# Attention units of both heads, sample steps in shared PSUM banks, and cached K cast and transposed by DMA

### What is the reference?

```python
def _branch_inputs(x, pos, norm_g, w_in, ln_g, ln_b):
    z = _rms_norm(x, norm_g) @ w_in                       # 2048 -> 7168
    q, k, v, ga, u, vc, gb = jnp.split(z, SPLITS, axis=-1)
    q = _rope(q.reshape(hs), pos); k = _rope(k.reshape(hs), pos)   # 16 heads x 64
    u = jax.nn.gelu(u)
    vc = _layer_norm(jax.nn.gelu(vc), ln_g, ln_b)
    return q, k, v, ga, u, vc, gb

# prompt and sample attention: for every (window, dilation) of
# ((128, 1), (512, 4), (2048, 16)): keys at distances 0, d, 2d, .., window;
# the three softmaxes are merged, weighted by their denominators
# chunk branch: o_chunk = u * (masked_w_s @ vc + b_s), in chunks of 128 positions

def _output(o_attn, ga, o_chunk, gb, x, w_out):
    a = o_attn.reshape(B, T, D_ATTN) * jax.nn.silu(ga)
    c = o_chunk * jax.nn.silu(gb)
    return x + jnp.concatenate([a, c], axis=-1) @ w_out
# then one final _rms_norm
```

### What was edited?

- A unit now holds both heads of a pair: one weight load of K, 512 columns of scores of two heads. The accumulators of both heads take four PSUM banks and are copied out once per pair, by ScalarE and VectorE.
- The scores of a sample step take a turn in the two banks of the units; its outputs lie in the gate bank that is idle at that time. The gate bank is copied to SBUF by VectorE, and the gate's function is taken from the copy.
- Cached K is cast to bf16 into a DRAM scratch during the K and V projection (8 DMAs), and loaded from there with transposing DMAs (16). The transposes on TensorE and their copy go.
- The first projection tiles are in another order, with the second to fourth weight piece used later; gate weights, masks and the first cached V are requested from within the projection's list of events; the tables have 8 buffers, the stored V two.

```diff
 def tile_list():
-    out = [nat(n, 0) for n in range(4)] + [nat(n, 1) for n in range(4)]
-    out += [nat(n, p) for n in (4, 5) for p in (0, 1)]
-    out += [nat(n, 2) for n in range(6)]
-    out += [nat(n, p) for n in (6, 7) for p in (0, 1, 2)]
-    out += [nat(n, 3) for n in range(8)]
+    out = [nat(n, 0) for n in range(4)]
+    out += [t for n in range(4) for t in (nat(n + 4, 0), nat(n, 1))]
+    out += [t for n in range(4) for t in (nat(n, 2), nat(n + 4, 1))]
+    out += [nat(n, 2) for n in range(4, 8)] + [nat(n, 3) for n in range(8)]
 def order_p():
+        if FIRST_MID <= k and (k - FIRST_MID) % 9 == 0 and (k - FIRST_MID) // 9 < 8:
+            ev.append(('PC', (k - FIRST_MID) // 9))
+        if k == LAST_OF_P[7] + 4:
+            ev.append(('PG', 0))
+        if k == LAST_OF_P[8] + 1:
+            ev.append(('PG', 1))
+        if k == NT - 1:
+            ev.append(('PG', 2))
 def order_a():
     for u in range(160):
-        h, i = u // 10, u % 10
+        h, i = u // 20, u % 20
         ev.append(('QK', u))
+        if ns < 32 and u >= 4 + 4.65 * ns and ns - np_ < 2:
+            ev.append(('SQ', ns))
+        if np_ < ns and u >= su[np_] + 2 and 2 <= gpos % 16 <= 11:
+            ev.append(('SP', np_, gpos // 16))
...
+        def ps_slot(n):
+            return ps[:, (4 + n % 2) * 512:(5 + n % 2) * 512]
+        def sample_out(it):
+            c = (6 + (SP_TILE[it] + 1) % 2) * 512
+            return ps[:, c:c + 8], ps[:, c + 8:c + 16]
 def unit_scores(u):
-            i = u % 10
-            if i < 2:
-                return [(sl(8 * i + s, 128, 16), sl(8 * i + s, 64, 16), 64 * s, 64) for s in range(8)]
+            i = u % 20
+            if i < 4:
+                return [(sl(4 * i + s, 128, 16), sl(4 * i + s, 64, 16), 128 * s, 64) for s in range(4)]
...
 def tensor_program(E):
-                        ins = E.matmul(out=ps_unit(u)[:, c:c + nq], lhsT=KT[:, hp, kt], rhs=QZ[:, e, qs], start=True, stop=True)
+                        ins = E.matmul(out=ps_unit(u)[:, c:c + 2 * nq].rearrange("p (e q) -> p e q", e=2), lhsT=KT[:, hp, kt], rhs=QZ[hp % 2][:, :, qs], start=True, stop=True)
...
-                    for m in range(8):
-                        ins = E.transpose(out=pkt[:, m, :], in_=Kc[qi % 2][:, m, 128 * sub:128 * sub + 128], identity=ident)
-                    ins.then_inc(s_strs, 1)
 def vector_program(E):
-                    E.tensor_copy(out=KTc[it % 2], in_=pkt).then_inc(s_ktc, 1)
+                elif ev[0] == 'GE':
+                    E.tensor_copy(out=gc[:, 0:nt], in_=gbank(g)).then_inc(s_gx, 1)
...
+        def load_cache_kt(E, qi):
+            cs = slice(256 * (qi // 4), 256 * (qi // 4) + 256)
+            E.dma_start_transpose(out=KTq[qi % 2], in_=kscr[qi % 4, :, cs]).then_inc(s_kc[qi % 2], 16)
+        def cast_cache(E, b, part):
+            if part == 0:
+                E.dma_start(out=kscr[b, 0:512, :].rearrange("(r i) c -> r i c", r=4), in_=ck[b, 1536:2048, :].rearrange("(i r) c -> r i c", r=4)).then_inc(s_pck, 16)
+            else:
+                E.dma_start(out=kscr[b, 512:1024, :].rearrange("(r i) c -> r i c", r=4), in_=ck[b].rearrange("(i r) c -> r i c", r=16)[0:4]).then_inc(s_pck, 16)
 def gpsimd_program(E):
+                elif ev[0] == 'PC':
+                    cast_cache(E, ev[1] // 2, ev[1] % 2)
+                elif ev[0] == 'PG':
+                    ...
-            E.wait_ge(s_mixd, 9)
-            E.wait_ge(s_tm, len(MULS))
-            ...
 def sync_program(E):
-            for hp in range(8):
-                if hp == 0:
-                    E.wait_ge(s_vcn, 8)
-                else:
-                    E.wait_ge(s_pv, 20 * hp - 8)
-                ...
+            for ev in ORDERA:
+                if ev[0] == 'PV' and ev[1] < 140 and ev[1] % 20 in (3, 11, 19):
+                    E.wait_ge(s_pv, ev[1] + 1)
+                    load_v(E, ev[1] // 20 + 1, ev[1] % 20 // 8)
+                elif ev[0] == 'CL':
+                    E.wait_ge(s_qk, SLOT_OF['SQ', 2 * ev[1] - 3] + 1)
+                    load_cache_kt(E, ev[1])
```

More of the change, by code:

```diff
@@ L126, in order_p @@
         if p < 4:
-            while st['t'] <= b:
+            while st['t'] <= (min(b + 1, 7) if k < FIRST_MID and p == 0 else b):
                 build(st['t'])
[L129 to L134, removed]
             if k == FIRST_MID - 4:
@@ L138, in order_p @@
                 build(st['t'])
-        if k == 1:
+        if k == 2:
             ev.append(('W', 2))
-        if k == 5:
+        if k == 8:
             ev.append(('W', 3))
@@ L184, in order_a @@
 def order_a():
[L186 to L190, removed]
     chunks = [(g, j) for g in range(NG - 3) for j in range(16)]
-    ev, pos, gpos, late = [], 2, 0, []
+    ev, gpos, late, made = [], 0, [], 0
+    ns, np_, su = 0, 0, []
     for u in range(160):
-        h, i = u // 10, u % 10
+        h, i = u // 20, u % 20
+        if h < 7 and i == 10:
+            ev.append(('QZ', h + 1))
         ev.append(('QK', u))
+        if ns < 32 and u >= 4 + 4.65 * ns and ns - np_ < 2:
+            ev.append(('SQ', ns))
+            su.append(u)
+            ns += 1
+        if made < len(late) and late[made][0] <= u:
+            ev.append(('GY', late[made][1]))
+            made += 1
         n = len(chunks) * (u + 1) // 160
@@ L206, in order_a @@
             ev.append(('PV', u - 2))
-        if h >= 1 and i == 0 and h < 15:
-            ev.append(('QZ', h + 1))
+        if np_ < ns and u >= su[np_] + 2 and 2 <= gpos % 16 <= 11:
+            ev.append(('SP', np_, gpos // 16))
+            np_ += 1
+            if np_ % 2 == 0 and np_ // 2 + 1 < 16:
+                ev.append(('CL', np_ // 2 + 1))
+            if np_ == 32:
+                ev.append(('WO', 8))
         if h >= 1 and i == 1:
             ev.append(('XC', h - 1))
-        if h >= 1 and i == 2:
-            ev.append(('FIN', h - 1))
@@ L213, in order_a @@
-        if late and late[0][0] <= u and not (h >= 1 and i in (1, 2)):
+        if h >= 1 and i in (2, 3, 4):
+            ev.append(('FIN', h - 1, i - 2))
+        if late and made and u >= late[0][0] + (3 if GTILES[late[0][1]][0] == 'a' else 0):
             ev.append(('GM', late.pop(0)[1]))
[L215 to L221, removed]
+            made -= 1
@@ L222, in order_a @@
+        if h >= 1 and i == 4:
+            ev.append(('WO', h - 1))
         if gpos >= 16 * (GPIECE_LAST[5] + 1) and ('WO', 9) not in ev:
             ev.append(('WO', 9))
-    ev += [('PV', 158), ('PV', 159), ('XC', 15)]
-    ev += [('GM', g) for (_, g) in late]
+    ev += [('PV', 158), ('PV', 159), ('XC', 7)]
+    ev += [('GY', g) for _, g in late[made:]]
+    ev += [('GM', g) for _, g in late]
     for g in range(NG - 3, NG):
-        ev += [('G', g, 0, 16), ('GE', g)]
+        ev += [('G', g, 0, 16), ('GE', g), ('GY', g)]
@@ L228, in order_a @@
         if g == NG - 3:
-            ev.append(('FIN', 15))
+            ev += [('FIN', 7, part) for part in range(3)]
     ev += [('GM', g) for g in range(NG - 3, NG)]
-    assert pos == len(ss), (pos, len(ss))
+    assert np_ == 32, np_
+    order = [e[0] + str(e[1]) for e in ev if e[0] in ('GE', 'GY', 'GM')]
+    assert all(order.index('GY%d' % g) < order.index('GE%d' % (g + 1)) for g in range(NG - 1))
+    assert all(order.index('GM%d' % g) < order.index('GY%d' % (g + 3)) for g in range(NG - 3))
@@ L232, in order_a @@
     return ev
 ORDERA = order_a()
+SLOTS = [(e[0], e[1]) for e in ORDERA if e[0] in ('QK', 'SQ')]
+SLOT_OF = {e: n for n, e in enumerate(SLOTS)}
+SP_TILE = {e[1]: e[2] for e in ORDERA if e[0] == 'SP'}
+SP_BEFORE = {g: max([it for it in SP_TILE if SP_TILE[it] < g], default=None) for g in range(NG)}
 def build_program():
@@ L311, in build_program @@
         of = [A.f32(512) for _ in range(3)]
-        vbf = [A.bf(768).rearrange("p (h a c) -> p h a c", h=4, a=3) for _ in range(3)]
-        tabs = [A.f32(128) for _ in range(5)]
+        vbf = [A.bf(768).rearrange("p (h a c) -> p h a c", h=4, a=3) for _ in range(2)]
+        tabs = [A.f32(128) for _ in range(7)]
         end_mark = A.p
@@ L351, in build_program @@
         SGs = A.bf(8 * 16).rearrange("p (h t) -> p h t", h=8)
+        PTs = [A.bf(72).rearrange("p (m q) -> p m q", m=9) for _ in range(2)]
+        PTsum = [A.f32(16) for _ in range(2)]
+        rDs = [A.f32(16) for _ in range(2)]
+        os_ = [A.f32(16) for _ in range(2)]
         assert A.p <= ln_mark
@@ L357, in build_program @@
         PTf = [A.bf(512) for _ in range(3)]
-        QZ = A.bf(2 * 1024).rearrange("p (e t) -> p e t", e=2)
-        KTc = [A.bf(8 * 128).rearrange("p (m c) -> p m c", m=8) for _ in range(2)]
+        QZ = [A.bf(2 * 1024).rearrange("p (e t) -> p e t", e=2) for _ in range(2)]
         rD = A.f32(1024)
[L361 to L366, removed]
+        gx = A.f32(352)
+        gc = A.f32(352)
+        gy = [A.bf(352) for _ in range(3)]
         assert A.p <= wm_mark
@@ L399, in wo_rows @@
             return [r[:, 0:1024], r[:, 1024:2048]]
[L401 to L405, removed]
```

(97 more changed lines are left out.)

274 lines of the change are left out of this document (135 added, 139 removed).

### What does the profiler show before the change?

How to read it: one execution, slowest core, us unless ns; L and a number is a source line. 1 busy time by engine, 2 the same in 40 slices (tenths; PEclk the granted TensorE clock), 3 DMA queues, 4 the chain that set the end, 5 groups by cost and what they waited for, 6 DMA issues and landing times.

```text
span 1215.0 us, 20635 instructions; the slowest of 8 cores (1202.4 to 1215.0 us)
## 1 busy us (share of the span) xinstructions
PE 1021.3 (84%) x6807; PEld 592.2 (49%) x6872; DVE 559.8 (46%) x915; ACT 457.1 (38%) x791; POOL 291.5 (24%) x305
## 2 busy tenths in 40 slices
PE   0459998999999898789999268889897797889996
PEld 0125444555554343345644146667675575644442
DVE  1237322565665601684166325555655454314343
ACT  2225332445453233442122125645555455521211
POOL 1114111222345611231033402423423322100000
PEclk9879999999999999899999669989999999899998
DMA  9777223233352399009800787899988977223332
GB/s 221 138 141 146 76 75 106 77 132 129 124 171 91 67 214 165 3 1 151 137 1 1 90 105 111 135 138 141 141 123 121 144 131 124 61 105 139 139 143 74
DMA packets 134950, 137.63 MB, mean 113 GB/s; under 512 B 42928, under 2 KB 122032, under 8 KB 129424
## 3 DMA queue, kind: packets, MB, share of 16 engines
q0 software_dynamic: 74320, 55.50, 34.9%
q1 hardware_dynamic: 60528, 80.82, 21.8%
HBM read 165.18 MB, written 26.54 MB: 158 GB/s over the span
## 4 chain that ended last, share of the span: by engine, by line
PE 62%; DMA 17%; DVE 7%; issue 7%; ACT 5%; POOL 1%; DVEq 0%; ACTq 0%; SPq 0%; POOLq 0%
PE ps L607 30%; PE ps L741 10%; PE ps L680 5%; DMA arena<-w_in 4%; PE ps L605 4%; PE ps L653 4%; DMA arena<-vscr 3%; PE ps L669 3%; DMA arena<-cv 3%; DMA v_own<-arena 2%; PE ps L591 1%; ACT arena L839 1%; DMA arena<-ck 1%; PE ps L617 1%; DMA arena<-b_s 1%
## 5 line engine op out<-in xcount | busy, mean ns | idle before, releaser
L607 PE MATMUL ps<-arena 128*128 128x512 bf16 (+1 forms) x2122 | 489.9, 385 | 64.9 <-DVE arena L900 32.5
L607 PEld LDWEIGHTS ps<-arena 128*128 128x128 bf16 (+1 forms) x2176 | 210.0, 99 | 311.9 <-issue 82.2
L1120 POOL TENSOR_TENSOR arena<-arena 128x512 f32<-128x512 f32 (+1 forms) x68 | 100.8, 1483 | 324.5 <-ACT arena L783 324.5
L680 PE MATMUL ps<-arena 128*128 128x344 bf16 (+1 forms) x768 | 151.2, 327 | 21.4 <-DMA arena<-w_in 13.3
L839 ACT ACTIVATE arena<-ps 128x512 bf16<-128x512 f32 x160 | 94.5, 593 | 158.0 <-PE ps L653 157.6
L921 DVE TENSOR_TENSOR arena<-arena 128x256 f32<-128x256 f32 (+1 forms) x68 | 68.1, 1001 | 150.2 <-ACT arena L783 149.0
L741 PE MATMUL ps<-arena 128*128 128x512 bf16 (+1 forms) x565 | 125.1, 382 | 5.3 <-DVE arena L1062 4.8
L1017 DVE TENSOR_TENSOR arena<-arena 128x512 bf16<-128x512 bf16 x160 | 76.7, 481 | 106.2 <-ACT arena L839 105.5
L653 PE MATMUL ps<-arena 128*128 128x64 bf16 (+2 forms) x592 | 104.7, 307 | 4.2 <-DVE arena L993 3.4
L680 PEld LDWEIGHTS ps<-arena 128*128 128x128 bf16 x768 | 80.5, 106 | 51.8 <-issue 24.3
L669 PE MATMUL ps<-arena 128*128 128x128 bf16 (+2 forms) x736 | 86.3, 264 | 21.9 <-DMA arena<-vscr 12.4
(11 more groups left out here) (108 smaller groups left out, 984.7 us busy)
## 6 DMA issues: line engine op xcount, KB each, us to landing
arena<-w_in POOLq DMA_DIRECT2D x10, 2048.0 KB, 25.2
arena<-x_halo SPq DMA_DIRECT2D x16, 1024.0 KB, 7.8
arena<-x_own SPq DMA_DIRECT2D x16, 1024.0 KB, 5.4
vscr<-arena SPq DMA_DIRECT2D x48, 192.0 KB, 2.3
arena<-w_in POOLq DMA_DIRECT2D x8, 1024.0 KB, 17.8
arena<-ck POOLq DMA_DIRECT2D x32, 256.0 KB, 8.9
arena<-cv POOLq DMA_DIRECT2D x32, 256.0 KB, 10.9
y_own<-arena SPq DMA_DIRECT2D x8, 1024.0 KB, 4.3
```

The source lines that it names most:

```text
L607: ins = E.matmul(out=nbank(k)[0:nt, :], lhsT=xnT[:, j, t0:t0 + nt], rhs=W[:, j, :], start=(j == 0), stop=(j == 15))
L680: ins = E.matmul(out=gbank(g), lhsT=WG[w % 3][:, j, cs:cs + 128], rhs=xnT[:, j, t0:t0 + nt], start=(j == 0), stop=(j == 15))
L1120: E.tensor_tensor(out=rt_.rearrange("p (h f) -> p h f", h=8)[0:nt], in0=raw_.rearrange("p (h f) -> p h f", h=8)[0:nt], in1=C, op=ALU.mult) ...
```

### What were the times without the change?

| | before |
|---|---|
| median of 3 runs | 1225.57 us |
| profiled execution: time, span of its slowest core | 1216.86 us, 1215.0 us |
| TensorE matmuls busy | 1021.3 us (84%) |
| VectorE, ScalarE, GpSimd busy | 559.8, 457.1, 291.5 us |
| attention stage (first gate or unit matmul to the output projection) | about 680 to 1078 us |

### What did the forecast say?

TensorE was taken to bound the kernel nearly everywhere; gains of 35 + 31 + 22 + 12 + 4 + 8 = 112 us, counted at three quarters (84), less 5 for casts, took 1216.9 to about 1138 us, range 1095 to 1190.

### Did it help?

New time over old: 0.9888, so faster.

The change made the kernel 1.1% faster: the ratio to the kernel before is 0.9888 (95% interval 0.9861 to 0.9915), 1207.62 us against 1221.47 us in the medians of 13 runs each. The profiled execution took 1207.62 us, its slowest core 1206.0 us. Some executions of either kernel were disturbed on one die; the ratios leave them out, the medians don't.

A forecast was written before the change was run, and what follows sets the result against it.

The forecast's parts named there:

- Casts of cached K into DRAM: Projection, around 400 to 480 us: casts compete with weight loads and stores, which no row prices; an estimated 5 us given back.
- Shared weight loads: Steady attention: both heads' score matmuls share one weight load, 592 become 296 of twice the width, 119 to 88 us.
- Transposes and scratch waits: Attention: 256 cache transposes leave TensorE, 22.2 us; value tiles requested half a pair earlier end 12.4 us of scratch-load waits.
- Half as many accumulator copies: Steady attention: half as many accumulator copies give some 4 us more.
- The stall at the start of attention: 680 to 740 us: gate weights and cache requested during the query projection, with DMA queues nearly empty, take back about 35 us.
- The start of the kernel: 40 to 80 us: second-piece weights are needed later, so perhaps 8 of the 24 idle us come back.
- The way to the other side: Attention: 16 loads each 10 us longer make it wait for cached K, adding 160 us, near 1290; slower given 0.08.
- three quarters of its sum: Whole kernel: terms sum to 112 us, but busy times overlap in the rows, so 84 us are counted.

### Why was the prediction wrong?

The forecast was 1138 us, range 1095 to 1190; the kernel took 1207.62, 1.1% less than before and not 6.5%. The main cause: two things that the change added each took some 30 us. The casts of cached K were priced at 5 us and cost 30 of the kernel's time (0.9641 of the time before without them, 0.9888 with them); the copy of the gate bank on VectorE was left out of the sum and cost 32 (0.9624 with ScalarE reading the bank ahead of it). A third step failed beside them: 31 us were expected from sharing weight loads, and next to nothing came.

- **Casts of cached K into DRAM, priced at 5 us.** This is the term that was most mis-sized. The forecast saw that they would meet weight loads and stores around 400 to 480 us, gave no rows for it, and put 5 us. It measured 35: the projection between input block 8 and the chunk branch grew from 312.5 to 347.8 us, with TensorE idle for 23.6 us in one piece for a weight load that had been requested 12 us after a cast in the same queue. With the casts left out (and the samples' keys with them) the stretch was back at 313.4 us and the kernel at 0.9641 of the time before, against 0.9888. Six of the eight casts cost 10 us of the 35; the other two met the stores and weight loads at a DMA share that was 1.10 before the change, and cost 25. Whether the load waited in line behind a cast or for its share of the engines stays open. Three buffers for stored V instead of two changed nothing (0.9874).
- **The gate's copy, not in the sum.** The change takes the gate's function from an SBUF copy that VectorE makes, so ScalarE, which runs its list in order, waited about 75 us in all for VectorE, with the next unit's scores ready behind it. With the first exponential taken from the PSUM bank ahead of the copy, the steady part of attention fell from 324.5 to 291.9 us and the kernel to 0.9624 of the time before. The forecast took TensorE as the bound nearly everywhere and gave the way over ScalarE no term. ScalarE was busy for only 38% of the span, but the chain from scores to exponential to mask to product goes through it. Of the 32 us, TensorE's waits for exponentials make some 17; the rest goes with a higher granted clock, which was not tried by itself.
- **Shared weight loads, 31 us.** Wrong at the step where mean busy times of 64, 128 and 256 columns were read as a large fixed part plus a small one per column. From start to start the 64-column matmul at stride 16 took 126 ns and the 128-column one 239: twice the width, twice the time. The queries' stride sets it: read at unit stride (the scores are then of the wrong queries) the same matmul took 68 ns, and the kernel 0.9718 of the time before. By medians the stride-16 part was 256 x 126 = 32.3 us before and 128 x 239 = 30.6 us after; all score matmuls together, from start to start, took 78 us before and 74 to 78 after.
- **Transposes and scratch waits, 22 and 12 us.** Both left TensorE's list as forecast. Their time did not show while the gate's copy was in the way: steady attention gained 5.5 us with it and 38.1 with the exponential ahead of it.
- **Half as many accumulator copies, 4 us.** TensorE's waits for these copies fell only from 7.2 to 5.2 us, and before the output projection it waited 9.0 us for VectorE's last gate, where it had waited 4.8; the stretch after the last exponential grew from 140.2 to 144.4 us.
- **The stall at the start of attention, 35 us.** Right in kind: the first ten units took 17.8 us and not 45.7, so 28 came back. With the requests for gate weights, masks and cached V put back behind the projection they took 25.4 us, and the kernel 6 us more than with the whole change (by the ratios 1.3%, but the kernel before was 0.6% faster beside that run). So early requests are a part of it, and cached K out of the same burst probably the rest, which was not run alone.
- **The start of the kernel, 8 us.** It gave 16 (179.0 to 162.9 us up to block 8), more than forecast; the order of tiles was not tried alone.
- **The way to the other side** had the transposing loads 10 us slower each, 160 us in all (1138 and 160 make 1298, not the 1290 that it names). It did not come: they landed in 8.8 us (median), and TensorE never waited for them.

Without the casts and with the gate's exponential from the bank the kernel took 0.9454 of the time before; the forecast was 0.935 (1138 of 1216.9 us). That is near it, partly by chance: the score matmuls gave next to nothing where 31 us were summed, the start gave 8 more, and the forecast had counted only three quarters of its sum.

### What carries over to other kernels?

Before a step is moved to another engine, follow the in-order list of the engine that now waits for it: ScalarE at 38% busy cost 32 us because one wait stood ahead of the next unit's exponential. Work that is moved to the DMA engines must be placed by the share of the stretch it falls in and by what is requested behind it: six casts in half-empty stretches cost 10 us, two among stores and weight loads 25. And price a matmul from start to start, at its real access pattern, not by its mean busy time.

### What did the runs show of the hardware?

The stride of the moving operand cost more than expected: for bf16 queries, 128 columns at a stride of 16 elements took 239 ns and at unit stride 68; 512 columns at a stride of 4 took 434 ns and at unit stride 215. These are medians from start to start, with the same keys as weights. The Trainium skill, page "SBUF — State Buffer", section "Door 1: The DMA port swizzle (why `[64,N]` ≈ `[32,N]`)", says that consecutive accesses to one 16-byte line run at full bandwidth, so that a stride of up to 8 bf16 elements is free. Here a stride of 4 already halved the speed, so for TensorE's moving operand the measurement decides.

In the kernel after, 15 transposing loads of 512 KB from DRAM landed in 4.2 to 24.3 us, median 8.8, beside other traffic at a DMA share of mostly 0.8 to 1.0, and no engine was seen to wait for them. In its steady attention a small wait removed brought back more than itself: with the gate's exponential taken ahead of VectorE's copy, 17 us of TensorE's waits for exponentials went, and the stretch was 32.6 us shorter, with the granted clock of 740 to 800 us at 0.94 where it was 0.86.
